# An eighth output chunk of an expert layer, held in left-over PSUM space or formed per superblock in a shared bank

## The chip, the cores and the metric

The kernel runs on one core of a Trainium2 chip. The metric is the device time of one execution in microseconds (us); the median of three runs of the kernel before is 4219.02 us.

## The reference, cut to what matters

Two layers work on 256 context tokens and 512 latent tokens of width 1024. Each layer ends with an expert stage, which the change touches in the second layer only:

```
def block(args):
    hb, eb, gb = args
    a = jnp.einsum('td,tkd->tk', hb, u_tab[eb])
    w = gb.astype(hb.dtype) * jax.nn.gelu(a, approximate=False)
    return jnp.einsum('tk,tkd->td', w, v_tab[eb])
...
x = x + mod[5] * peer(modulate(rmsnorm(x, ln2_w[layer]), mod[3], mod[4]), ...)
```

There are 16384 experts, and each token uses 128 of them. The kernel before computes most tokens densely: for these it forms U times h for all experts, multiplies by a gate matrix that is zero where an expert was not chosen, and multiplies by V. The other tokens are computed by gathering the rows of their own experts.

## The kernel before, in words

**Stages.** For each layer: normalisation and input projection, a recurrence, attention, output projection, routing, building of the gate matrix, and the expert stage. The expert stage of the second layer ("layer two" here, index 1 in the code) lasts from about 3230 us to the end of the trace at 4219 us. It has 320 dense tokens (`DENSE`, L82; 448 in layer one) and 192 gathered ones, each of them a unit of row work (`UNITS`, L85; 320 in layer one).

**Superblocks.** The 128 blocks of 128 experts are taken in 64 superblocks of two. A superblock has four weight tiles of 128 by 1024: u0, u1 (columns of U) and v0, v1 (rows of V). Every tile is split in two parts, hi and lo, since the product is formed in three passes, hi by hi, hi by lo and lo by hi (`three`). `three` is therefore three pairs of weight load and matmul. ScalarE makes the hi part (`split_hi`, L1441), VectorE the lo part (`split_lo`, L2027), in a ring of four tiles; SyncE loads `raw` in pairs of tiles (L1252 to L1256) once the tiles two pairs before have been split in hi and lo.

**TensorE** (`superblock`, L1140 to L1165). In superblock s it forms u0 of s+1 (eight chunks into `psA[:, 0]`, `apply_u`), then the first four pieces of v0 of s, then u1 of s+1 into the same bank, then the other pieces of v0, then v1. `apply_v` adds the V product of one block to the resident pieces of the output, which stay in PSUM over all 64 superblocks. PSUM has eight banks of 512 columns. One is that of the U tiles, so seven are left for eight output chunks k of 128 features. In layer one 448 columns fill most of a bank, so chunk 7 is not resident: `cycled` (L1131) forms it once per superblock from v0 and v1 in the bank of the U tiles, and VectorE adds it to `xT`. In layer two 320 columns leave 192 free in each bank, and chunk 7 lies in two resident pieces there: 192 columns behind chunk 0 in bank 0 and 128 columns behind chunk 1 in bank 1 (`RESIDENT`, L90 to L92). `CYCLED` (L93) says which chunk is cycled, and is `None` for layer two.

```
if CYCLED[l] is None:
    passed[0] += 1
v1 = next_tile()
pe.wait_ge(w_ready, seen.upto(w_ready))
apply_v(v1, 1, range(0, 3), False, end)
if CYCLED[l] is not None:
    if end:
        pe.wait_ge(cycled_free, seen.upto(cycled_free))
    cycled(v0, v1)
    passed[0] += 1
apply_v(v1, 1, range(3, len(pieces)), False, end)
passed[0] += 1
```

`passed` is the count of tiles that TensorE is done with; it is signalled (`tile_passed`) with the first matmul after them, and frees a slot of the split ring. Where a chunk is cycled, TensorE also waits ahead of u0 (L1144 to L1145) until VectorE has taken the chunk out of the bank (`cycled_free`), and ahead of `cycled` until ScalarE has read u1's product (`gelu_ready`).

**ScalarE** in an iteration s of its loop (L1970 to L1983, layer two): `gelu` of u0 of s+1 (L1939), split of tile `base`, the weight of one gathered row (`weigh`, L1959 and L1961: gelu of a dot, times its gate; it waits for that dot), `gelu` of u1, weigh, split of `base+1`, split of `base+2`, `high` of c=0 (L1946, the hi part of the gated matrix W), split of `base+3`, `high` of c=1, weigh. Tiles `base` to `base+3` are those of the next superblock but one.

**VectorE** follows an order written out by hand (L2686 to L2704). In layer two it is: product with the gates for c=0 (L2632), accumulate one gathered row (`y_tok`, L2663), split_lo of `base`, dot of one gathered row (`rows`, L2651, with a short read of its accumulator), product for c=1, split_lo of `base+1`, accumulate, [with a cycled chunk: wait for `cycled_full` and add the chunk to `xT`, L2697 to L2699], split_lo of `base+2`, `low` of c=0 (L2637, the lo part of W), dot, split_lo of `base+3`, `low` of c=1, accumulate, dot.

```
if CYCLED[l] is not None:
    dve.wait_ge(cycled_full, seen.upto(cycled_full))
    add_chunk(psA[:, 0, 0:n], CYCLED[l], 0, n).then_inc(cycled_free, 1)
```

**GpSimd** issues the gathers (L1397), 3 per superblock in layer two, after `w_ready` of the superblock before, into a ring of six rows, and loads the gates (L1388). The split order, the row work and the loads of a superblock are the same before and after.

**End of the stage.** VectorE waits for `resident_full` and adds every resident piece to `xT` (`add_chunk`, L2642), nine of them in layer two; then TensorE turns the gathered rows' results and VectorE adds those (L2723).

Of the kernel before, what the change touches and what calls it, by code (L numbers as in the profile page):

```python
# [23 lines left out]
DEPTH = 2  # L24
D = 1024
KD = D // P
# [55 lines left out]
DENSE = ((NCTX + HALF, NLAT - HALF), (NCTX + P + HALF, NLAT - P - HALF))  # L82
# [4 lines left out]
PAIRS = ((0, 2, 16, 0), (2, 2, 8, 32), (4, 4, 4, 48), (8, 8, 2, 64))  # L87
NCAND = 80

RESIDENT = (tuple((k, 0, DENSE[0][1], k, 0) for k in range(KD - 1)),  # L90
            tuple((k, 0, DENSE[1][1], k, 0) for k in range(KD - 1)) +
            ((KD - 1, 0, 192, 0, 320), (KD - 1, 192, 320, 1, 320)))  # L92
CYCLED = (KD - 1, None)  # L93
DRAIN = ((0, 2, 4), (1, 3), (5, 6))


# [52 lines left out]
def build_program(nc, mod_pairs, mod_tiles, tiles, x_in, consts, params, bmod, cond, cond_rows, arow, aws, bw, keys, lblog, rope, expert_pairs, rows0, rows1, gates, out):  # L149
# [307 lines left out]
    def resident(q):  # L457

        return psV[:, q] if q < 4 else psA[:, q - 3]
# [56 lines left out]
    def _(pe):  # L516
# [14 lines left out]
        def next_tile():  # L531

            n = tile_n[0]
            tile_n[0] += 1
            pe.wait_ge(hi_done, seen.upto(hi_done))
            pe.wait_ge(lo_done, seen.upto(lo_done))
            return n % SPLIT
# [567 lines left out]
        def experts(l):  # L1105
# [12 lines left out]

            pieces = RESIDENT[l]

            def apply_v(w, c, part, first=False, end=False):

                for i in part:
                    k, a, b, q, c0 = pieces[i]
                    closing = all(p[3] != q for p in pieces[i + 1:])
                    ins = three(resident(q)[:, c0:c0 + b - a], split_hi[:, w, k], split_lo[:, w, k], W_hi[l][:, c, a:b],
                                W_lo[l][:, c, a:b], first and c0 == 0, end and closing)
                    if end and i == len(pieces) - 1:
                        ins.then_inc(resident_full, 1)

            def cycled(w0, w1):  # L1131

                k = CYCLED[l]
                pe.wait_ge(gelu_ready, seen.at(gelu_ready, seen.n[gelu_ready] + 2))
# [5 lines left out]
            def superblock(first=False, end=False):  # L1140

                if not end:
                    u0 = next_tile()
                    if not first and CYCLED[l] is not None:  # L1144
                        pe.wait_ge(cycled_free, seen.upto(cycled_free))  # L1145
# [7 lines left out]
                apply_v(v0, 0, range(4, len(pieces)), first)  # L1153
# [7 lines that stand above are left out]
# [18 lines left out]
            pe.wait_ge(y_ready, seen.upto(y_ready))  # L1179
            if CYCLED[l] is not None:  # L1180
                pe.wait_ge(cycled_free, seen.upto(cycled_free))
# [831 lines left out]
    def _(dve):  # L2013
# [607 lines left out]
        def experts(l):  # L2621
# [18 lines left out]
            def add_chunk(ps, k, a, b):  # L2640

                return V.scalar_tensor_tensor(xT[:, k, s0 + a:s0 + b], ps, mod[:, l * 48 + 40 + k, 0:1],  # L2642
                                              xT[:, k, s0 + a:s0 + b], ALU.mult, ALU.add)
# [22 lines left out]
            def row_work(count):  # L2666

                for _ in range(count):
                    k = unit[0]
                    unit[0] += 1  # L2670
                    if k == 0:
                        dot(0)
                    elif k % 2 and (k + 1) // 2 < UNITS[l]:
                        dot((k + 1) // 2)
                    elif k < 2 * UNITS[l]:
                        accumulate(k // 2 - 1 if k % 2 == 0 else UNITS[l] - 1)
# [9 lines left out]
            for s in range(NSUPER):  # L2686
# [9 lines left out]
                row_work(spread[2])  # L2696
                if CYCLED[l] is not None:  # L2697
                    dve.wait_ge(cycled_full, seen.upto(cycled_full))
# [12 lines left out]
            for i, banks in enumerate(DRAIN):  # L2711
                for q in banks:
                    for k, a, b, _, c0 in [p for p in RESIDENT[l] if p[3] == q]:
                        ins = add_chunk(resident(q)[:, c0:c0 + b - a], k, a, b)
# [266 lines left out]
```

## Time and profile before

| | |
|---|---|
| median of three runs | 4219.02 us (4217.18 to 4225.48) |
| the profiled execution, span | 4219.0 us |
| TensorE busy (matmul) | 3869.5 us, 92% |
| TensorE weight loads busy | 3337.2 us, 79% |
| VectorE busy | 3528.4 us, 84% |
| ScalarE busy | 1945.1 us, 46% |
| GpSimd busy | 1105.8 us, 26% |
| mean granted TensorE clock | 0.955 |

A busy time is the sum over an engine's instructions; TensorE's matmuls are pipelined, so their records overlap and the start-to-start distance tells their cost, not their length. A VectorE instruction's record can also overlap the start of the next one by some 0.08 us. In a timeline the bracket says how long the engine was idle ahead of the instruction, and what released it. The profiled span and the median of the runs agree.

### The profile page before, as it was taken

How to read it: one execution, taken by the hardware profiler on the slowest of the kernel's cores; microseconds unless marked ns; L12 is line 12 of the kernel's file. 1: busy time of each engine (PE TensorE's matmuls, PEld its weight loads, DVE VectorE, ACT ScalarE, POOL GpSimd, SP SyncE). 2: the span in 40 equal slices, each digit the busy share in tenths (PEclk: the TensorE clock that was granted, in tenths of full speed). 3: DMA queues.
4: the chain of work that ended last, by engine and by line, in shares of the span. 5: the costliest groups of instructions: out<-in, count | busy, mean ns of one | idle time of the engine just before them, and what ended most of it. 6: DMA issues, size and time to landing. Idle time of an engine off the chain costs nothing. (4 is left out here: it accounts for less than half of the span.)

```text
span 4219.0 us, 69815 instructions
## 1 busy us (share of the span) xinstructions
PE 3869.5 (92%) x23631; PEld 3337.2 (79%) x23631; DVE 3528.4 (84%) x6910; ACT 1945.1 (46%) x3599; POOL 1105.8 (26%) x1095
## 2 busy tenths in 40 slices
PE   7969989988999999999999897898868999999998
PEld 6854468877888888888888776336767999999998
DVE  5387948999799999999999966666998899999998
ACT  4367532147444444444444355654246444444443
POOL 0000000039443434434334300000046333333332
PEclk9979999869999999999999998999979999999999
DMA  5102321246899999999999821112237999999997
GB/s 194 55 17 65 89 67 46 70 123 191 326 382 364 381 364 381 370 372 370 384 366 383 333 66 46 44 45 77 68 100 247 371 369 376 369 376 369 377 368 290
DMA packets 246997, 1018.18 MB, mean 241 GB/s; under 512 B 17121, under 2 KB 115521, under 8 KB 146641
## 3 DMA queue, kind: packets, MB, share of 16 engines
q0 software_dynamic: 85296, 599.59, 36.7%
q1 hardware_dynamic: 161504, 416.31, 28.2%
q8 instruction: 82, 1.34, 0.1%
q14 instruction: 115, 0.93, 0.1%
HBM read 963.34 MB, written 52.43 MB: 241 GB/s over the span
## 5 line engine op out<-in xcount | busy, mean ns | idle before, releaser
L1397 POOL DMA_INDIRECT rows<-rows,pick_i x512 | 790.6, 1544 | 1156.5 <-DVE y_tok L2663 653.2
L525 PE MATMUL psA<-h_hi,split_hi 128*128 128x448 f32 (+3 forms) x2768 | 971.8, 351 | 88.8 <-DVE xT L2642 54.7
L2027 DVE TENSOR_TENSOR split_lo<-raw,split_hi 128x1024 fp32r<-128x1024 f32 x596 | 727.9, 1221 | 303.2 <-ACT split_hi L1441 296.8
L525 PE MATMUL psA<-h_lo,split_hi 128*128 128x448 f32 (+3 forms) x2768 | 952.1, 344 | 0.0
L525 PE MATMUL psA<-h_hi,split_lo 128*128 128x448 f32 (+3 forms) x2768 | 951.8, 344 | 0.0
L1441 ACT ACTIVATE split_hi<-raw 128x1024 fp32r<-128x1024 f32 x596 | 628.3, 1054 | 304.2 <-DMA raw<-expert_pairs 153.4
L525 PEld LDWEIGHTS psA<-h_hi,split_hi 128*128 128x128 f32 x2768 | 527.5, 191 | 165.6 <-issue 112.8
L2651 DVE CUSTOM_DVE_ANT_1 rows<-rows,h_wide 128x1024 f32<-128x1024 f32 x512 | 624.8, 1220 | 25.5 <-DMA rows<-rows,pick_i 23.4
L2663 DVE SCALAR_TENSOR_TENSOR y_tok<-rows,pick_w,y_tok 128x1024 f32<-128x1024 f32 x444 | 569.1, 1282 | 5.9
L525 PEld LDWEIGHTS psA<-h_hi,split_lo 128*128 128x128 f32 x2768 | 527.3, 190 | 35.6
L525 PEld LDWEIGHTS psA<-h_lo,split_hi 128*128 128x128 f32 x2768 | 527.9, 191 | 33.3
L1959 ACT ACTIVATE pick_w<-pick_w 128x1 f32<-128x1 f32 x512 | 103.8, 203 | 833.2 <-DVE pick_w L2651 830.9
L525 PE MATMUL psV<-W_hi,split_hi 128*128 128x448 f32 (+2 forms) x1280 | 420.7, 329 | 5.0 <-DVE W_lo L2637 5.0
L525 PE MATMUL psV<-W_lo,split_hi 128*128 128x448 f32 (+2 forms) x1280 | 417.0, 326 | 0.0
L525 PE MATMUL psV<-W_hi,split_lo 128*128 128x448 f32 (+2 forms) x1280 | 416.9, 326 | 0.0
L525 PE MATMUL psA<-W_lo,split_hi 128*128 128x448 f32 (+1 forms) x896 | 308.1, 344 | 0.0
L525 PE MATMUL psA<-W_hi,split_hi 128*128 128x448 f32 (+1 forms) x896 | 307.8, 344 | 0.0
L525 PE MATMUL psA<-W_hi,split_lo 128*128 128x448 f32 (+1 forms) x896 | 307.6, 343 | 0.0
L525 PE MATMUL psA<-onehot 128*128 128x128 f32 x1536 | 223.0, 290 | 50.0 <-POOL onehot L1371 33.1
L525 PEld LDWEIGHTS psV<-W_hi,split_hi 128*128 128x128 f32 x1280 | 241.3, 189 | 24.7 <-DVE W_lo L2637 11.8
L525 PEld LDWEIGHTS psA<-onehot 128*128 128x128 f32 x1536 | 188.8, 194 | 84.4 <-issue 82.1
L525 PEld LDWEIGHTS psV<-W_hi,split_lo 128*128 128x128 f32 x1280 | 241.7, 189 | 9.1
(344 smaller groups left out, 6321.3 us busy)
## 6 DMA issues: line engine op xcount, KB each, us to landing
raw<-expert_pairs SPq DMA_DIRECT2D x256, 1024.0 KB, 7.2
gates<-g_buf SPq DMA_DIRECT2D x22, 2048.0 KB, 8.7
raw<-tiles SPq DMA_DIRECT2D x84, 512.0 KB, 3.7
raw<-mod_tiles SPq DMA_DIRECT2D x80, 512.0 KB, 3.6
g_in<-gates POOLq DMA_DIRECT2D x32, 896.0 KB, 9.0
g_in<-gates POOLq DMA_DIRECT2D x32, 640.0 KB, 5.9
mod_w<-mod_pairs SPq DMA_DIRECT2D x8, 1024.0 KB, 19.9
rows<-rows,pick_i POOLq DMA_INDIRECT x512, 8.4
```

The costliest lines, as they stand in the source:

```text
L525: ins = nc.tensor.matmul(out_, lhsT, rhs, start=start, stop=stop)
L1397: nc.gpsimd.indirect_dma_start(rows[l][:, b, :], None, (rows0, rows1)[l], bass.IndirectOffsetOnAxis(pick_i[:, u:u + 1], 0))\
L1441: A(split_hi[:, n % SPLIT].rearrange("p k n -> p (k n)"), raw[:, n % RAW, :], ACT.Copy).then_inc(hi_done, 1)
L1959: A(w, w, ACT.Gelu).then_inc(act_chain, 1)
L2027: V.tensor_tensor(split_lo[:, n % SPLIT].rearrange("p k n -> p (k n)"), raw[:, n % RAW, :], split_hi[:, n % SPLIT].rearrange("p k n -> p ( ...
L2651: V.tensor_tensor_reduce(row, row, h_token(j), 1.0, 0.0, ALU.mult, ALU.add, pick_w[:, u:u + 1]).then_inc(dot_done, 1)
L2663: ins = V.scalar_tensor_tensor(y_, row, pick_w[:, u:u + 1], y_, ALU.mult, ALU.add)
```

## The change

Layer two takes the form of layer one: chunk 7 is no longer in two resident pieces, but cycled through the U tiles' bank and added to `xT` once per superblock. Layer one is untouched. Everything under `CYCLED[l] is not None` in the code above thereby becomes active in layer two, and everything under `is None` falls away.

```
-RESIDENT = (tuple((k, 0, DENSE[0][1], k, 0) for k in range(KD - 1)),
-            tuple((k, 0, DENSE[1][1], k, 0) for k in range(KD - 1)) +
-            ((KD - 1, 0, 192, 0, 320), (KD - 1, 192, 320, 1, 320)))
-CYCLED = (KD - 1, None)
+RESIDENT = tuple(tuple((k, 0, DENSE[l][1], k, 0) for k in range(KD - 1)) for l in range(DEPTH))
+CYCLED = (KD - 1, KD - 1)
 DRAIN = ((0, 2, 4), (1, 3), (5, 6))
```

## Rows read from the trace of the kernel before

**Rows 1.** The page: busy time of each engine over the whole span.
```profile
span 4219.0 us, 69815 instructions
...
PE 3869.5 (92%) x23631; PEld 3337.2 (79%) x23631; DVE 3528.4 (84%) x6910; ACT 1945.1 (46%) x3599; POOL 1105.8 (26%) x1095
```

**Rows 2.** Busy time by stretch (stretch, length, busy (instructions), clock, DMA share, GB/s).
```profile
3600.00:3700.00 100.00, 99.99 (x685) 97.25 (x684) 90.57 (x115) 48.42 (x95) 31.39 (x24) 1.00 0.96 375
...
3305.70:3320.68 14.98, 14.98 (x104) 14.56 (x103) 13.63 (x17) 7.11 (x15) 4.66 (x3) 1.00 1.00 388
```

**Rows 3.** Waits, layer two, 3306.27 to 4174.69 us (58 superblocks): total us, times, longest.
```profile
PEld psA L525 <- ACT gel L1939: 15.2, 57, 0.3
PEld psV L525 <- DVE W_lo L2637: 9.6, 56, 0.5
...
DVE split_lo L2027 <- ACT split_hi L1441: 72.0, 59, 1.6
```

**Rows 4.** Timeline of VectorE, one superblock of layer two (start, length).
```profile
3603.95 0.08 DVE L2651 DVE_READ_ACCUMULATOR2_ANT pick_w<- 128x1 f32 x1
3603.95 0.49 DVE L2632 TENSOR_TENSOR gel<-gel,g_in 128x320 f32<-128x320 f32 x1
3605.66 1.23 DVE L2027 TENSOR_TENSOR split_lo<-raw,split_hi 128x1024 fp32r<-128x1024 f32 x1 [1.22 <-ACT split_hi L1441]
3606.92 1.28 DVE L2663 SCALAR_TENSOR_TENSOR y_tok<-rows,pick_w,y_tok 128x1024 f32<-128x1024 f32 x1
3608.12 1.22 DVE L2027 TENSOR_TENSOR split_lo<-raw,split_hi 128x1024 fp32r<-128x1024 f32 x1
...
3620.63 1.23 DVE L2027 TENSOR_TENSOR split_lo<-raw,split_hi 128x1024 fp32r<-128x1024 f32 x1 [1.21 <-ACT split_hi L1441]
```

**Rows 5.** Timeline of ScalarE, the same superblock.
```profile
3604.07 0.20 ACT L1959 ACTIVATE pick_w<-pick_w 128x1 f32<-128x1 f32 x1 [2.84 <-DVE pick_w L2651]
3604.31 0.29 ACT L1961 ACTIVATE pick_w<-pick_w,pick_g 128x1 f32<-128x1 f32 x1
3604.51 2.14 ACT L1441 ACTIVATE split_hi<-raw 128x1024 fp32r<-128x1024 f32 x2
...
3614.62 1.06 ACT L1441 ACTIVATE split_hi<-raw 128x1024 fp32r<-128x1024 f32 x1 [2.72 <-DMA raw<-expert_pairs]
```

**Rows 6.** Timeline of TensorE's matmuls, the next superblock's v0 and v1.
```profile
3616.89 0.25 PE L525 MATMUL psV<-W_hi,split_hi 128*128 128x192 f32 x1
...
3617.20 0.25 PE L525 MATMUL psV<-W_hi,split_hi 128*128 128x128 f32 x1
...
3617.51 0.36 PE L525 MATMUL psV<-W_hi,split_hi 128*128 128x320 f32 x1
3617.71 0.31 PE L525 MATMUL psV<-W_lo,split_hi 128*128 128x320 f32 x1
...
3618.15 0.31 PE L525 MATMUL psV<-W_lo,split_hi 128*128 128x320 f32 x1
```

**Rows 7.** Timeline of VectorE, the adds at the end of layer two.
```profile
4203.53 1.33 DVE L2642 SCALAR_TENSOR_TENSOR xT<-psV,mod,xT 128x320 f32<-128x320 f32 x3
4204.78 0.54 DVE L2642 SCALAR_TENSOR_TENSOR xT<-psA,mod,xT 128x320 f32<-128x320 f32 x1
4205.24 1.26 DVE L2642 SCALAR_TENSOR_TENSOR xT<-psV,mod,xT 128x320 f32<-128x320 f32 x3
4206.42 1.00 DVE L2642 SCALAR_TENSOR_TENSOR xT<-psA,mod,xT 128x320 f32<-128x320 f32 x2
```

**Rows 8.** Timeline of layer one, VectorE and TensorE around the add of its cycled chunk.
```profile
1504.43 0.68 DVE L2642 SCALAR_TENSOR_TENSOR xT<-psA,mod,xT 128x448 f32<-128x448 f32 x1
1505.02 1.22 DVE L2027 TENSOR_TENSOR split_lo<-raw,split_hi 128x1024 fp32r<-128x1024 f32 x1
...
1505.24 0.46 PE L525 MATMUL psA<-h_hi,split_hi 128*128 128x448 f32 x1 [0.77 <-DVE xT L2642]
...
1527.49 0.70 PE L525 MATMUL psA<-h_hi,split_hi 128*128 128x448 f32 x1 [2.36 <-DVE xT L2642]
...
1530.60 0.54 PE L525 MATMUL psA<-h_hi,split_lo 128*128 128x448 f32 x1
1530.98 0.36 PE L525 MATMUL psA<-h_hi,split_hi 128*128 128x448 f32 x1
```

## The prediction

> **What bounds the kernel now.** I began with the totals of the page [rows 1]: TensorE 92%, VectorE 84% over the span. That points at TensorE, but the change touches one stage only, so I looked at layer two's expert stage alone. There TensorE shows 99.99 of 100 us busy, its weight loads 97.25, VectorE 90.57, and the clock is at its full level, 1.00 (2.4 GHz) [rows 2]. One superblock takes 14.97 us: a VectorE split that comes once in each starts at 3605.66 and again at 3620.63 [rows 4].
>
> Busy TensorE is not yet bounding TensorE, since its matmuls overlap. So the waits decide [rows 3]. In 58 superblocks TensorE's weight loads wait 57 times for ScalarE's gelu (0.27 us each) and 56 times for VectorE's W_lo (0.17 us each). Its matmul records hide these gaps. VectorE never waits for TensorE. It has one wait: 59 times, 1.22 us, for ScalarE's split_hi.
>
> What is that wait? VectorE's dot ends at 3604.03 [rows 4]. ScalarE has idled for it, weighs the row (3604.07 and 3604.31) and then splits, two tiles in 2.14 us from 3604.51, so the first is done near 3605.6 [rows 5]; VectorE's split_lo starts at 3605.66. The wait of VectorE is thus started by VectorE's own dot. VectorE and ScalarE form a ring that TensorE isn't part of: 13.63 us of VectorE work (17 instructions, [rows 2]) and the 1.2 us detour make up 14.97. TensorE follows that ring with roughly 0.4 us of slack per superblock. **VectorE's order of work is the bound**, not TensorE, though only just.
>
> **TensorE's part.** Removed: in each of 128 V tiles two pieces of three matmuls. They start at 3616.89 and the next piece at 3617.51, so six matmuls take 0.62 us (0.103 each). Three matmuls of 320 columns go from 3617.71 to 3618.15, 0.44 us, so 0.147 each [rows 6]. Added: three of 320 per tile. Saved: 0.62 − 0.44 = 0.18 us per tile, 0.36 per superblock, 23 us in 64. TensorE's work of about 14.5 us per superblock falls to about 14.2. Since it is not the bound, I count this as 0. If VectorE were out of the way it would be the whole gain.
>
> A rule speaks against even that gain. The Trainium skill (TensorE: Matmul & The Clock Gate, section Back-to-back issue gap) has isolated matmuls spaced by N/2.4 + 2.5 ns. By that, an estimate, 192 and 128 columns would cost 138.3 ns together and 320 columns 135.8, so undoing the pieces would return 2.5 ns a pass, 1 us in all; the same section says that pairs with weight loads space wider when they are small, and with that the rows agree.
>
> **VectorE's part.** Added: one add of 128x320 from PSUM per superblock, between y_tok (3606.92) and split_lo (3608.12), where VectorE is now back to back [rows 4]. The same form stands in the final adds: one starts at 4204.78, the next instruction at 4205.24, so it takes 0.46 us of VectorE's time (0.54 on its record) [rows 7]. Bounds: the cycled add of layer one, 448 wide, in the same place, takes 0.59 (1504.43 to 1505.02) [rows 8]; the narrowest add of the drain, 128 wide, takes 0.26 (the three from 4205.24 take 1.18, of which two are of 0.46) [rows 7]. I take 0.46, the same shape. Can the 1.22 us wait absorb it? No: the wait lies ahead of the add, and its start is set by the dot before, which the add pushes back with all else. So 64 × 0.46 = +29.4 us on the path; by the bounds +17 to +38.
>
> Removed from VectorE: two adds of the drain, on the path at the end. Those from 4203.53 take 1.25, two of them 0.46, so 192 columns take 0.33; with the 0.26 that is −0.6 us.
>
> **The new waits.** Call zero the moment VectorE is through the add and starts the split_lo behind it. The order of VectorE then runs over 15.43 us (14.97 + 0.46).
> - TensorE ahead of u0 waits for the add. Queued behind this are the whole superblock and the signal that v1 is passed. In layer one the matmul came at 1505.24, 0.13 after the add's record ended; here that is 0.2 after zero. Then u0 ends at 3.9, four pieces of v0 at 5.7, u1 at 9.2, three of v0 at 10.5, three of v1 at 11.8, the cycled six at 12.7, the rest of v1 at 14.5. The next release is at 15.6. So TensorE idles 1.1 us per superblock, at no cost.
> - VectorE ahead of the add waits for the cycled six. They are complete at 12.9; VectorE arrives at 15.0. No wait, 2.1 us to spare. Queued behind it would be everything.
> - TensorE ahead of the cycled six waits for gelu of u1: u1 complete at 9.4, gelu at 9.8, needed at 11.8. VectorE's product of it comes at 10.8, also in time.
> - The slot of v0 is freed after the six instead of before v1: ScalarE's split of the third tile starts at 13.0 and ends at 14.1, W_hi at 14.6; VectorE needs them at 15.4 and 16.7. The slot of v1 is freed by u0's first matmul at 0.6, behind the wait: split_hi done at 1.7, VectorE needs it at 2.8. 1.1 us to spare, the tightest of these.
> - SyncE's loads follow VectorE's splits. A pair was issued after the split that ended at 3606.9 and let ScalarE go at 3614.62 [rows 4, 5], 7.7 us. The order between has grown by 0.46, so the load has more room, and traffic of 375 GB/s falls by 3%. GpSimd's gathers follow W_lo and y_tok on VectorE and shift with them.
>
> Sum: +29.4 − 0.6 = +28.8. The profiled execution has 4219.0 us, and so has the median of the runs: 4247.8, so **4248 us**. About 0.2% (8 us) is what a measurement can tell from no change.
>
> **Rivals.**
> - *TensorE is the bound (faster).* For it: 99.99% busy, weight loads 97%. The decisive place is the 1.22 us wait of VectorE. If it were set by TensorE or by the loads, a part of 0.46 us or more would be free to take in the add, and TensorE's 0.36 per superblock would count: 4219 − 23 = 4196. Against: ScalarE idles 2.84 us for VectorE's dot just ahead [rows 5], and TensorE waits for VectorE's side in nearly every superblock [rows 3]. Chance 5%. The Trainium skill (Perfetto Trace Analysis, section Identifying the Most-Contended Engine) judges TensorE by its weight loads' busy share and calls the engine with the highest occupancy the one to optimize; by that rule this rival would win.
> - *It cancels.* Part of the add is hidden and part of TensorE's gain counts, or the new form costs as much as it saves: 4211 to 4227. Only if both half-mechanisms were at work. 5%.
> - *TensorE's new idle costs its clock.* In layer one, after 2.36 us of waiting for the add, matmuls ran at about 0.37 us from 1527.49 to 1530.98, at 1.2 GHz; after 0.77 us they didn't [rows 8]. With 1.1 us of idle we are between. One such stretch of 3.5 us costs TensorE half, 1.7 us, of which 1.1 is slack: 0.6 us. In every superblock +38 us more: 4286. In one of four: 4258. For it: it happens in layer one now and then. Against: 1.1 is nearer to 0.77, and the slack covers most of it. 8%.
> - *A freed slot or a load comes too late* and VectorE waits again for split_hi, by up to the 0.36 that the six matmuls move v0's signal on their own and some 0.2 for the wake-up: up to 0.5 us × 64, to 4280. 7%.
> - That the change does not do what it says: the cycled code is that of layer one, with this layer's sizes; nothing else reads the pieces. I give it nothing of its own.
>
> **How the numbers follow.** The forecast has 75%, over 4236 to 4256 by its own bounds. Slower in all: 75 + 8 + 7 = 90%; same 5%; faster 5%. The range takes in the forecast's own bounds and the milder halves of the two slow rivals: 4236 to 4266. Left out are faster and cancelled (10%) and the worst of the slow ones (some 7%).
>
> **What would show it.** In the changed profile of layer two: a superblock of 15.43 us; VectorE's only wait still 1.2 us for split_hi, none ahead of the add; the adds 64 times at 0.54 us; TensorE idle some 1.0 us per superblock, released by the add, and its waits for gelu and W_lo gone; 1.00 as clock; weight loads down by 384. Layer one unchanged. I am wrong if a superblock is 14.6 us (TensorE bound), if VectorE waits for `psA` ahead of the add, if the split_hi wait grows or shrinks by more than 0.1 us, or if the clock falls in stretches.

## The result, and the profile after

The changed kernel takes 4244.2 us (median of 4 runs, 4238.5 to 4247.9), the kernel before 4218.4 us beside it: a ratio of 1.0054, with a 95% interval of 1.0039 to 1.0069. It is slower by 0.5%. The profiled execution of the changed kernel spans 4246.1 us, 27.1 more than that of before.

The page of the changed kernel, its totals (they answer to [rows 1]):

```profile
span 4246.1 us, 69235 instructions
...
PE 3829.0 (90%) x23247; PEld 3305.2 (78%) x23247; DVE 3557.9 (84%) x6972; ACT 1964.0 (46%) x3599; POOL 1109.8 (26%) x1095
```

TensorE has 384 pairs of weight load and matmul fewer and 40 us less busy time; VectorE has 62 instructions more (64 adds in the loop, two fewer at the end) and 29.5 us more busy time. The kernel became longer by almost what VectorE got.

Busy time by stretch in layer two (they answer to [rows 2]), then the waits of the changed kernel from 3320 to 4195 us, 57 superblocks (they answer to [rows 3]):

```profile
3600.00:3700.00 100.00, 92.29 (x619) 90.48 (x618) 91.78 (x118) 48.16 (x91) 28.87 (x22) 1.00 0.92 356
```

```profile
ACT gel L1937 <- PE psA L523: 128.7, 113, 1.8
...
ACT split_hi L1439 <- PE psA L523: 83.5, 57, 1.5
...
DVE split_lo L2025 <- ACT split_hi L1439: 69.2, 57, 1.2
PE psA L523 <- DVE xT L2640: 62.4, 57, 1.1
ACT split_hi L1439 <- PE psV L523: 37.6, 57, 1.2
```

TensorE's waits for gelu and W_lo are gone, and in their place stands one wait of 1.09 us per superblock for the add. VectorE's only wait is the one it had: 57 times, 1.21 us, for split_hi. The clock stays at 1.00.

The timeline of VectorE in one superblock of the changed kernel (it answers to [rows 4]):

```profile
3598.89 1.23 DVE L2025 TENSOR_TENSOR split_lo<-raw,split_hi 128x1024 fp32r<-128x1024 f32 x1 [1.22 <-ACT split_hi L1439]
3600.16 1.28 DVE L2661 SCALAR_TENSOR_TENSOR y_tok<-rows,pick_w,y_tok 128x1024 f32<-128x1024 f32 x1
3601.36 0.55 DVE L2640 SCALAR_TENSOR_TENSOR xT<-psA,mod,xT 128x320 f32<-128x320 f32 x1
3601.82 1.21 DVE L2025 TENSOR_TENSOR split_lo<-raw,split_hi 128x1024 fp32r<-128x1024 f32 x1
...
3614.33 1.23 DVE L2025 TENSOR_TENSOR split_lo<-raw,split_hi 128x1024 fp32r<-128x1024 f32 x1 [1.21 <-ACT split_hi L1439]
```

From 3598.89 to 3614.33 are 15.44 us, against 14.97. The add starts without a wait and the next instruction follows 0.46 us later. The same superblock on TensorE, and on ScalarE (the latter answers to [rows 5]):

```profile
3602.03 0.41 PE L523 MATMUL psA<-h_hi,split_hi 128*128 128x320 f32 x1 [1.10 <-DVE xT L2640]
```

```profile
3602.48 1.06 ACT L1439 ACTIVATE split_hi<-raw 128x1024 fp32r<-128x1024 f32 x1 [1.48 <-PE psA L523]
...
3605.85 0.44 ACT L1937 ACTIVATE gel<-psA 128x320 f32<-128x320 f32 x1 [0.59 <-PE psA L523]
...
3611.13 0.44 ACT L1937 ACTIVATE gel<-psA 128x320 f32<-128x320 f32 x1 [1.79 <-PE psA L523]
3612.75 0.20 ACT L1957 ACTIVATE pick_w<-pick_w 128x1 f32<-128x1 f32 x1 [1.18 <-DVE pick_w L2649]
...
3614.87 1.06 ACT L1439 ACTIVATE split_hi<-raw 128x1024 fp32r<-128x1024 f32 x1 [0.65 <-PE psV L523]
```

Count from 3601.82, the end of the add. TensorE restarts 0.2 later. ScalarE splits the fourth tile at 0.7, takes u0's gelu at 4.0 and u1's at 9.3, and gets the slot of v0 at 13.0. ScalarE now waits for TensorE, and still VectorE does not, since each of these is done before it asks.

### The profile page after: what moved, and what is told of

The parts are those of the page before. It is cut to its first block and busy times, and to the rows that moved or that the text cites. A ratio compares the mean times of both kernels' runs of the same rounds, so it can differ in the third digit from the quotient of the medians.

```text
span 4246.1 us, 69235 instructions
## 1 busy us (share of the span) xinstructions
PE 3829.0 (90%) x23247; PEld 3305.2 (78%) x23247; DVE 3557.9 (84%) x6972; ACT 1964.0 (46%) x3599; POOL 1109.8 (26%) x1095
## 5 line engine op out<-in xcount | busy, mean ns | idle before, releaser
L523 PE MATMUL psV<-W_hi,split_hi 128*128 128x448 f32 (+1 forms) x1024 | 346.4, 338 | 2.8 <-DVE W_lo L2635 2.8
L523 PE MATMUL psA<-W_hi,split_hi 128*128 128x448 f32 (+1 forms) x1024 | 346.8, 339 | 0.8 <-ACT gel L1937 0.8
L523 PE MATMUL psA<-W_lo,split_hi 128*128 128x448 f32 (+1 forms) x1024 | 346.9, 339 | 0.0
L523 PE MATMUL psV<-W_lo,split_hi 128*128 128x448 f32 (+1 forms) x1024 | 346.8, 339 | 0.0
L523 PE MATMUL psV<-W_hi,split_lo 128*128 128x448 f32 (+1 forms) x1024 | 346.6, 339 | 0.0
L523 PE MATMUL psA<-W_hi,split_lo 128*128 128x448 f32 (+1 forms) x1024 | 346.6, 338 | 0.0
L1937 ACT ACTIVATE gel<-psA 128x448 f32<-128x448 f32 (+1 forms) x256 | 126.0, 492 | 258.9 <-PE psA L523 258.9
L1369 POOL TENSOR_SCALAR onehot<-cst,first_key 128x128 f32<-128x128 f32 x288 | 227.1, 795 | 0.3
```

The source lines that it names most:

```text
L523: ins = nc.tensor.matmul(out_, lhsT, rhs, start=start, stop=stop)
L1369: ins = nc.gpsimd.tensor_scalar(onehot[:, g % 4, 0, 2 + j], iota, first_key[:, g % 4, j:j + 1], None, ALU.is_equal)
L1937: A(gel[l][:, c], psA[:, 0, 0:n], ACT.Gelu).then_inc(gelu_ready, 1)
```

## The experiments

The two theories: VectorE's order of work, with the detour over ScalarE, sets the pace of layer two, and the add is the whole cost; or TensorE sets it, through its work or through the new hand-over of the bank.

### The add alone, and TensorE's work alone

Run e1, the changed kernel without the add:

```
-add_chunk(psA[:, 0, 0:n], CYCLED[l], 0, n).then_inc(cycled_free, 1)
+if l:
+    dve.sem_inc(cycled_free, 1)
+else:
+    add_chunk(psA[:, 0, 0:n], CYCLED[l], 0, n).then_inc(cycled_free, 1)
```

> The changed kernel, with the cycled chunk of layer two still formed on TensorE and VectorE still waiting for it and releasing the bank, but without the add to xT (chunk 7 of layer two's dense tokens lacks its expert output). Theory (VectorE's order is the bound, the add is the whole cost): a superblock of layer two goes back to 14.97 us, so the time falls to that of the kernel before less 0.6 us for the two adds missing in the drain, within 4 us of it. Rival (the bound is TensorE, or its wait for the bank): TensorE still has its wait; if the hand-over itself were the cost the time would stay near that of the changed kernel; if TensorE's saving counted once the add is gone, it would be 23 us below the kernel before.

Measured: 4220.1 us against 4220.5, ratio 1.0001 (0.9992 to 1.0010). Two of VectorE's waiting splits in its timeline stand 14.97 us apart:

```profile
3605.09 1.23 DVE L2025 TENSOR_TENSOR split_lo<-raw,split_hi 128x1024 fp32r<-128x1024 f32 x1 [1.21 <-ACT split_hi L1439]
...
3620.06 1.23 DVE L2025 TENSOR_TENSOR split_lo<-raw,split_hi 128x1024 fp32r<-128x1024 f32 x1 [1.21 <-ACT split_hi L1439]
```

All else of the change, the hand-over and the late release of v0 included, costs nothing that shows (the interval is 4 us to either side), and TensorE's saving brings nothing.

Run e2, the kernel before without the two pieces:

```
-            tuple((k, 0, DENSE[1][1], k, 0) for k in range(KD - 1)) +
-            ((KD - 1, 0, 192, 0, 320), (KD - 1, 192, 320, 1, 320)))
+            tuple((k, 0, DENSE[1][1], k, 0) for k in range(KD - 1)))
```

> The kernel before without the two pieces of chunk 7 in layer two (that part of the output is left out), 768 pairs of weight load and matmul fewer, about 1.23 us of TensorE per superblock. Theory (VectorE's order is the bound): no change beyond the two adds missing in the drain, -0.6 us; a superblock stays at 14.97 us and TensorE shows some 1.2 us more idle in each. Rival (TensorE is the bound): 64 x 1.23 = 79 us faster. A middle case, TensorE's 0.4 us of waits are real slack but the ring also speeds up: up to 20 us faster.

Measured: 4223.3 us against 4220.5, ratio 1.0010 (1.0001 to 1.0019), which is within the 0.2% that can be told from no change; its profiled span is 4218.7. So taking 768 pairs off TensorE gained nothing of the 79 us. Its weight loads' timeline shows where they went:

```profile
3610.01 0.19 PEld L524 LDWEIGHTS psV<-W_hi,split_hi 128*128 128x128 f32 x1 [1.49 <-DVE W_lo L2636]
```

The wait for W_lo, 0.17 us in the same place before [rows 3], is now 1.49. That answers the TensorE rival.

### The same instruction in two places

Run e6 adds to the kernel before one VectorE instruction of the add's shape, at the add's place:

```
 if s + 1 < NSUPER:
     product(1, s + 1)
 split_to(min(base + 2, end))
 row_work(spread[2])
+if l:
+    flat = y_last[:].rearrange("p k t -> p (k t)")
+    V.scalar_tensor_tensor(flat[:, 0:n], xT[:, 7, s0:s0 + n], mod[:, l * 48 + 47, 0:1],
+                           xT[:, 6, s0:s0 + n], ALU.mult, ALU.add)
```

Run e7 puts the same lines ahead of `split_to(min(base + 2, end))`, the split that waits.

> The kernel before with one more VectorE instruction per superblock of layer two, 128x320 from SBUF into a buffer that nobody reads, where the changed kernel has its add. TensorE's work is untouched. Theory: the instruction takes some 0.45 us of VectorE's order, so 64 x 0.45 = +29 us, about the loss of the changed kernel plus at most 2 us. Rival (the loss comes from TensorE's new wait or from the later release of v0): no more than 5 us of change here.

> The same extra VectorE instruction in the kernel before, but put between the product of u1 and the split_lo behind which VectorE waits 1.22 us for ScalarE. Theory (that wait is started by the dot ahead of it and has a fixed length): the instruction is taken in by the wait, which shrinks from 1.22 to about 0.77 us; time within 2 us of the kernel before. Rival (VectorE is simply short of time, its busy sum counts): +29 us, as in the run with the instruction behind the wait.

Measured: e6 4251.0 us, ratio 1.0067 (1.0053 to 1.0081); e7 4220.2 us, ratio 1.0000 (0.9991 to 1.0009). The timelines of VectorE, e6 first:

```profile
3604.13 0.55 DVE L2699 SCALAR_TENSOR_TENSOR y_last<-xT,mod 128x320 f32<-128x320 f32 x1
3604.59 1.22 DVE L2027 TENSOR_TENSOR split_lo<-raw,split_hi 128x1024 fp32r<-128x1024 f32 x1
```

```profile
3600.04 0.54 DVE L2697 SCALAR_TENSOR_TENSOR y_last<-xT,mod 128x320 f32<-128x320 f32 x1
3601.33 1.23 DVE L2027 TENSOR_TENSOR split_lo<-raw,split_hi 128x1024 fp32r<-128x1024 f32 x1 [0.75 <-ACT split_hi L1441]
```

One instruction of 0.46 us, 64 times: 28 us by the ratio and 30 by the medians in the one place, 0 in the other, where the wait shrank from 1.22 to 0.75 us. The cost of an instruction is that of its place. e6 has no change of TensorE's work at all and reproduces the changed kernel's loss: its superblock takes 15.42 us in the mean (113 starts of W_lo from 3300.0 to 4163.7 us, 56 superblocks), as the changed kernel's does.

Run e5 moves the real add of the changed kernel to the place of e7:

> The changed kernel with the add of the cycled chunk put ahead of the split_lo behind which VectorE waits 1.22 us, instead of behind it. Theory: the wait takes in the add if the cycled chunk is complete by then, which needs TensorE to run some 2 us earlier against VectorE than now; nothing holds it back, as its wait for the bank falls away. Then 14.97 us a superblock, and the time of the kernel before less 0.6 us. Rival (TensorE can't run earlier, since it waits for W_lo and gelu, so VectorE waits for the chunk ahead of the add): VectorE idles up to 2 us there, and the time is that of the changed kernel or up to 60 us more.

Measured: 4217.1 us against 4216.4, ratio 1.0004 (0.9996 to 1.0013). VectorE's timeline:

```profile
3611.89 0.55 DVE L2640 SCALAR_TENSOR_TENSOR xT<-psA,mod,xT 128x320 f32<-128x320 f32 x1
3613.19 1.23 DVE L2025 TENSOR_TENSOR split_lo<-raw,split_hi 128x1024 fp32r<-128x1024 f32 x1 [0.75 <-ACT split_hi L1439]
```

The loss is gone, by the order alone. TensorE did run earlier: its wait for the add was gone, and it waited for W_lo instead, 0.6 us a superblock on its weight loads (32.7 us in 53 waits).

### Taking the wait away

Runs e3 (from the kernel before) and e4 (from the changed one) give ScalarE another order in layer two, so that its split_hi no longer stands behind the weight that waits for VectorE's dot:

```
-spread = ((1, 1, 1, 1, 1), (0, 1, 1, 0, 1))[l]
+spread = ((1, 1, 1, 1, 1), (0, 1, 0, 1, 1))[l]
```

The numbers say how many gathered rows ScalarE weighs at each of five places in its order, for layer one and for layer two.

> The kernel before, with one change of ScalarE's order in layer two: the second weight of a gathered row in each superblock is formed after W_hi of c=0 instead of ahead of the split_hi for which VectorE waits. Theory (the 1.22 us wait of VectorE is ScalarE waiting for VectorE's own dot): the wait goes, VectorE's order falls to some 13.75 us, TensorE becomes the bound at 14.5 to 14.6 us a superblock: 64 x 0.4 = 26 us faster, about 4193. Rival 1 (loads bound at some 375 GB/s, 5.57 MB a superblock): no change, below 5 us. Rival 2 (the wait is the DMA's or TensorE's): no change, and ScalarE then waits for tile_passed or raw there.

> The changed kernel with the same change of ScalarE's order. Theory: VectorE's order with the add is 15.43 - 1.22 = 14.21 us, TensorE's work 14.2 to 14.3 with its restart behind the wait for the bank: a superblock of about 14.3 us, 64 x 1.1 = 72 us faster than the changed kernel, about 4174, and 19 us faster than the kernel before with the same order: the change pays once TensorE is the bound. Rival (loads bound, 5.57 MB at the 372 to 388 GB/s seen): 14.4 to 14.9 us, 4180 to 4212, with VectorE waiting for split_hi behind raw.

Measured, on one chip, against 4216.4 us of the kernel before: e3 4186.3 us, ratio 0.9931 (0.9918 to 0.9945); e4 4173.2 us, ratio 0.9902 (0.9888 to 0.9916). Busy time in the same stretch, e3 and then e4:

```profile
3600.00:3700.00 100.00, 100.00 (x704) 100.00 (x703) 94.31 (x117) 49.74 (x97) 31.26 (x24) 1.00 0.96 381
```

```profile
3600.00:3700.00 100.00, 99.40 (x673) 98.46 (x672) 98.31 (x127) 50.60 (x98) 34.00 (x25) 1.00 0.97 388
```

With 102 matmuls in a superblock, 704 in 100 us make 14.49 us each; the splits in its timeline are 14.53 apart. TensorE is now the bound in e3: its weight loads don't pause, and ScalarE waits for TensorE to free a slot. VectorE's wait of 1.22 us has become two shorter ones in most superblocks, which start with ScalarE's own waits for TensorE (e3, 3320 to 4140 us, 56 superblocks):

```profile
ACT split_hi L1441 <- PE psA L525: 93.2, 56, 1.7
...
ACT split_hi L1441 <- PE psV L525: 46.5, 56, 0.8
DVE split_lo L2027 <- ACT split_hi L1441: 36.7, 109, 1.0
```

With 96 matmuls a superblock, 673 in 100 us make 14.26 us in e4; over a longer stretch its adds stand 14.30 apart. There both engines are at 98% and more. So the change is worth some 0.2 us a superblock, 13 us by the medians and 14 by the profiled spans (4183.2 and 4169.1), **once VectorE has room**. From the first to the last W_lo of layer two alone it is 11 (918.9 and 907.7 us). I had expected 19.

Run e9, e4 with the early add:

> The changed kernel with the late weight in layer two and the add ahead of the split_lo as in e5. With the wait gone there is nothing for the add to hide in: VectorE's order stays at 14.21 us and TensorE's at 14.2. Theory: within 8 us of the run with the add in its own place (4173), and TensorE's remaining waits for the add gone. Rival (TensorE must now run ahead of VectorE and waits for W_lo, as it did with the early add): 0.1 to 0.3 us a superblock more, 4180 to 4192.

Measured: 4178.4 us, ratio 0.9912 (0.9897 to 0.9927) against 0.9902 of e4. The intervals overlap; the place of the add no longer matters clearly, as there is no wait for it to hide in. TensorE's waits for the add are gone, and small ones for gelu and W_lo stand in their place (27 and 19 of its weight loads, 6.8 and 6.4 us in all from 3320 to 4140 us).

Run e8 gives layer one the same order, since there VectorE also waits 1.08 us for split_hi once a superblock:

```
-spread = ((1, 1, 1, 1, 1), (0, 1, 1, 0, 1))[l]
+spread = ((1, 1, 0, 2, 1), (0, 1, 0, 1, 1))[l]
```

> The changed kernel with the later weight of a gathered row in both layers (layer one: the third weight of a superblock also moves behind W_hi of c=0). Theory: in layer one VectorE's wait of 1.08 us for split_hi has the same cause, so its order of 20.65 us falls to some 19.6 and TensorE with 96 matmuls of 448 columns (0.205 us each, 19.7 us, and its restart) becomes the bound near 19.9: 64 x 0.7 = 45 us below the changed kernel with the late weight in layer two alone, about 4130. Rival (loads bound in layer one, 7.45 MB a superblock at the 371 GB/s seen there is 20.1 us, and rows come late now and then): some 0.3 us a superblock or less, 4155 to 4173.

Measured: 4104.5 us against 4214.9, ratio 0.9742 (0.9728 to 0.9756), **2.6% faster than the kernel before**. Layer one in that run:

```profile
1200.00:1400.00 200.00, 199.92 (x977) 183.08 (x976) 196.99 (x245) 85.10 (x183) 86.16 (x57) 1.00 0.99 397
```

977 matmuls in 200 us, 96 a superblock, make 19.65 us, against 20.65 of a smooth superblock before. I expected 4130, and missed it by 25 us. I had added a restart to TensorE's 19.7 us, but with no wait there is none: from 1200 to 2200 us its waits for the add fell from 38.1 us in e4 to 1.2. And I had counted from a smooth superblock, while the mean over the loop, by the starts of W_lo, fell from 20.8 us in e4 to 19.8, 1.0 us and not 0.7. VectorE's own waits for late rows stayed as they were (6.0 us in e4, 7.3 here). The rival, loads bound at 371 GB/s, is wrong: they ran at 397.

Last, what the change is worth on this best order: e10 is the kernel before with it, e11 is e8 again, on one chip.

> The kernel before with the later weight of a gathered row in both layers. Theory (the change is worth TensorE's saving once VectorE has room): layer two as in e3, 14.53 us a superblock, layer one as in e8: about 68 us below e3's 4186, so 4118, and 13 us above the changed kernel with the same order. Rival (the gain of e4 over e3 was chance): equal to the run beside it within 4 us.

> The kernel of e8 once more, on the chip of e10, so that the two can be compared: 4105 us. Theory: 13 us below e10. Rival: equal to it within 4 us.

Measured: e10 4121.5 us, ratio 0.9762 (0.9747 to 0.9776); e11 4114.5 us, ratio 0.9750 (0.9737 to 0.9764). The difference has the sign of e3 and e4, but is 7 us by the medians where 13 were expected, and the intervals overlap. The profiled spans differ by 13.0 (4120.6 and 4107.6), but not all of that is the change's: from the first to the last W_lo of layer one, whose code is the same in both, are 1251.2 and 1245.6 us, and of layer two 917.9 and 910.4. So the profiles put the gain in layer two's loop at 7.5 us here and at 11.2 in e3 and e4. That the change gains there is likely; its size, some 5 to 13 us, is not settled.

## Why the prediction was right, point by point

- **The bound.** TensorE was 99.99% busy and not the bound: e2 took a twelfth of its work in layer two away and gained nothing. The two small waits of its weight loads and VectorE's lack of a wait for TensorE [rows 3] had said so. By the rule of the Trainium skill (Perfetto Trace Analysis, section Identifying the Most-Contended Engine), which goes by the highest occupancy and judges TensorE by its share of peak arithmetic and its weight loads' busy share, the rival would have won. In this trace the engine with weight loads at 97% did not set the pace, and e2 decides against the rule here.
- **The detour.** That VectorE's 1.22 us wait was started by its own dot was read from [rows 4, 5]. e7 (the wait takes in work) and e3 (another order of ScalarE removes it) show it. The sum beside it was a little short: 13.63 and 1.22 make 14.85 of the 14.97 us. The rest are short gaps between VectorE's records, such as the 0.03 us ahead of 3606.92 [rows 4].
- **TensorE's saving at 0.** Right while VectorE is the bound: e1. The slack of 0.4 us showed in e3 as 14.97 − 14.53 = 0.44. That the saving would be "the whole gain" with VectorE out of the way was too much: e4 ran below e3 by 0.2 us a superblock, out of 0.36 forecast from [rows 6]. VectorE at 98% still holds TensorE up there: the weight loads pause for 11.4 us in some 57 superblocks (3320 to 4140 us), 0.2 us in the mean, and never in e3. The formula of the Trainium skill (TensorE: Matmul & The Clock Gate, section Back-to-back issue gap), by which two pieces cost TensorE next to nothing more than one, is for isolated matmuls, and the same section says that pairs with weight loads space wider when they are small. The trace agrees with the latter: the two pieces take 0.207 us a pass [rows 6], where the formula, an estimate, has 0.138.
- **The add at 0.46 us.** Measured 0.46 (3601.36 to 3601.82), and e6 gave the same without any change on TensorE. Over the loop the first and last starts of W_lo tell the mean, here of the kernel before and then of the changed one:

```profile
L2637 DVE TENSOR_TENSOR W_lo<-gel,W_hi x116: 491/492/495, 3309.4 to 4165.8; 128x320 fp32r<-128x320 f32 x116
```

```profile
L2635 DVE TENSOR_TENSOR W_lo<-gel,W_hi x112: 491/493/494, 3309.8 to 4160.9; 128x320 fp32r<-128x320 f32 x112
```

There are two in each superblock, 2.8 us apart, so (856.4 − 2.8) / 57 = 14.975 us before and (851.1 − 2.8) / 55 = 15.424 after. The difference of 0.448, 64 times, is 28.7 us, so the term of 29.4 was 0.7 too high.
- **The new waits.** Forecast and measured, from the end of the add: restart 0.2 and 0.2; split of the fourth tile 0.6 and 0.7; gelu of u0 4.1 (u0's end at 3.9 and the 0.2 that the prediction adds for u1) and 4.0; gelu of u1 9.4 and 9.3; the cycled six complete 12.9 and 12.8; v0's slot 13.0 and 13.0; TensorE's idle time 1.1 and 1.10. All covered: VectorE has no wait but the one it had. Only the load was sooner than the 7.7 us that I gave it (7.1 and 7.6 in two superblocks), at no effect. One rival was sized wrongly: it lets v0's signal come later by 0.36 us, but by the list itself the signal now stands 2.2 us further on, behind three pieces of v1 and the cycled six, less the 0.6 of the two pieces that v0 lost. It did no harm since the split is done at 14.1 and VectorE asks for it at 15.4.
- **The clock.** The granted clock stayed at 1.00 with 1.1 us of idle in each superblock, so that rival fell.
- **The sum.** 4248 us forecast, 4244.2 measured. Of the +28.8 the profiled executions show 27.1, the medians 25.8, and the ratio 22.8 (16.5 to 29.1 by its interval). The stage from its first product to the first add of the drain grew by 28.4 (from 961.3 to 989.7 us). What came before it was 0.9 us shorter, where the two kernels are the same: that is of the run.
- **The drain at −0.6.** The end behind that first add became shorter by 0.4 us. Seven adds take 3.3 us where nine took 3.9, as forecast. But the wait for TensorE behind them grew and gave 0.26 back, so not all of the two adds was on the path. The next instruction, in the kernel before and then in the changed one:

```profile
4210.01 3.69 DVE L2723 SCALAR_TENSOR_TENSOR xT<-psV,mod,xT 128x128 f32<-128x128 f32 x16 [2.59 <-PE psV L1191]
```

```profile
4237.14 3.69 DVE L2721 SCALAR_TENSOR_TENSOR xT<-psV,mod,xT 128x128 f32<-128x128 f32 x16 [2.85 <-PE psV L1189]
```

## What to carry to other kernels

Before an instruction is moved from a busy engine to another, find which engine waits for which: an engine that is 100% busy with overlapping instructions can still follow another, and then its savings are worth nothing. An instruction costs what its place costs; look for the wait that it can stand in (0 against 29 us here). And where an engine waits for work that it has itself just enabled on another, break that ring first: one weight moved in ScalarE's order gave 30 us in layer two (e3, ratio 0.9931) and another some 67 in layer one (from 0.9902 in e4 to 0.9742 in e8), and only then did the change of this study begin to pay.

## What the runs showed of the hardware that was not expected

- The core moved 395 to 398 GB/s over stretches of 200 us in e8 (layer one), at a DMA share of 0.99. The 372 GB/s at a share of 0.96 of the kernel before looked like a limit and was only the demand.
- A VectorE instruction on 128x320 f32 took 0.46 us of the engine's time whether its operand came from PSUM (the add) or all from SBUF (e6), though its record is 0.55 us long: the start of the next one is the number to use.
- TensorE idle for 1.1 us in every 15.4 kept its full clock over the whole stage (1.00 in each stretch of 25 us from 3275 to 4225 us).
